# Query and key rows normed and rotated inside the stage of their products, branch products in two parts, 512 wide and 512-byte aligned operands

### What is the reference?

```python
p = modulate(x, norm1_g, shift, scale) @ w_in          # pool, q, k, v, rwkv, gates
q, k = rms_norm(q.reshape(L, 8, 64), q_norm_g), rms_norm(k.reshape(L, 8, 64), k_norm_g)
q, k = axial_rope(q, ang_r, ang_c), axial_rope(k, ang_r, ang_c)     # latent rows only for k
att = diff_attn(q, k, v)
merged = sum(sigmoid(gate[n]) * (branch[n] @ w_br[n]) for n in range(3))
x = x + mod[2] * (merged @ w_out)                      # a gated addition
x = x + mod[5] * hier_moe(modulate(x, ...))
# second block, twice: x = x + gate * (mix @ w_out); x = x + gate * (ffn @ ffn_down)
return rms_norm(x, final_norm)
```

### What was edited?

In the stage of the query, key and value products, ScalarE evicts the results. Each row tile of q and k is squared by ScalarE, summed by VectorE, rooted by ScalarE, and scaled and rotated by VectorE, at fixed visits of the stage's loop; the two stages behind it are gone. The branch products become three float32r matmuls each, their inputs are rounded within the stage (`own`), and their first weights are brought a stage ahead. The "N" products of seven stages (pool; query, key and value; the five gated additions) go from 256 to 512 wide, with fewer contraction rows in a step. The parts of inputs and weights are aligned to 512 bytes (the weights of one stage to 32). The gate rows are kept interleaved in DRAM and read by VectorE with a stride. Loads of rows come after the second step's weights. The last squares of the closing stage are one 512 wide tile.

```diff
-    return [ctx.enter_context(nc.sbuf_tensor(f"{name}_{nc.next_id()}", [P, k, tokens], F32R, side=side)) for name in ("leading", "rest")]
+    return [ctx.enter_context(nc.sbuf_tensor(f"{name}_{nc.next_id()}", [P, k, tokens], F32R, side=side, align_bytes=512)) for name in ("leading", "rest")]
...
-    return [(w_in[:, 2048:2048 + 256], 0, KD, 256), (w_in[:, 512:768], 0, KD, 256), (w_in[:, 0:256], 0, KD, 256),
-            (w_in[:, 3968:3968 + 256], 0, KD, 256), (a["w_out"][:, 0:256], 0, KD, 256),
+    return [(w_in[:, 2048:2048 + 256], 0, KD, 256), (w_in[:, 512:1024], 0, KD // 2, 512), (w_in[:, 0:512], 0, KD // 2, 512),
+            (w_in[:, 3968:3968 + 256], 0, KD, 256), (a["w_br"][0][:, 0:256], 0, KB, 256), (a["w_out"][:, 0:512], 0, KD // 2, 512),
...
-    steps = [(j, w, n, results, k0, min(k0 + size, kt)) for j, (w, n, results) in enumerate(jobs) for k0 in range(0, kt, size)]
+    bounds = [-(-kt * q // k_chunks) for q in range(k_chunks + 1)]
+    steps = [(j, w, n, results, k0, k1) for j, (w, n, results) in enumerate(jobs) for k0, k1 in zip(bounds, bounds[1:])]
...
-        leading, rest = [[ctx.enter_context(nc.sbuf_tensor(f"{name}_{nc.next_id()}", [P, size, width], F32R)) for _ in range(2 if split else 0)]
+        leading, rest = [[ctx.enter_context(nc.sbuf_tensor(f"{name}_{nc.next_id()}", [P, size, width], F32R, align_bytes=32 if whole is not None else 512)) for _ in range(2 if split else 0)]
...
+            def round_own(act, s):
+
+                x, hi, lo = own[s]
+                for k in range(kt):
+                    nc.scalar.copy(hi[:, k, :], x[:, k, :]).then_inc(own_rounded_sem, 1)
+
+            def part_own(dve, s):
+
+                x, hi, lo = own[s]
+                first = kt * sum(q < s for q in own)
+                for k in range(kt):
+                    dve.wait_ge(own_rounded_sem, first + k + 1)
+                    nc.vector.tensor_tensor(lo[:, k, :], x[:, k, :], hi[:, k, :].bitcast(F32), ALU.subtract).then_inc(own_parted_sem, 1)
...
+                        if of_visit is not None:
+                            of_visit(eng, ends[s] + i)
+                        if visited is not None:
+                            visited(eng, ends[s] + i, read_sem)
...
+    rows = [row for row, of in enumerate(GATE_ROWS) if of[0] == i]
+    for q, row in enumerate(rows):
+        chunk, kind = GATE_ROWS[row][1:]
+        nc.gpsimd.tensor_copy(m.gate_columns[:, q, :], m.mod[:, i, KD * chunk:KD * (chunk + 1), kind]).then_inc(m.gate_column_sem, 1)
+        m.gate_columns_made += 1
+    pool.wait_ge(m.gate_column_sem, m.gate_columns_made)
+    for q, row in enumerate(rows):
+        n = m.gate_run[row]
+        pool.dma_start(m.gate_dram[row].rearrange("(h p f) -> p h f", p=P, f=n), m.gate_columns[:, q, :].rearrange("p (h f) -> p h f", f=n)).then_inc(m.gate_kept_sem, 16)
+        m.gates_kept += 16
...
+class RowNorms:
+
+
+    def __init__(self, nc, m):
+        self.nc, self.m = nc, m
+        self.squared_sem, self.summed_sem, self.rooted_sem, self.turned_sem = [
+            nc.alloc_semaphore(name) for name in ("rows_squared", "rows_summed", "rows_rooted", "rows_turned")]
+        heads = lambda x, t: x[:, t, :].rearrange("p (n e) -> p n e", e=HD)
+        query, key = m.qk_gain[:, 0:HD], m.qk_gain[:, HD:2 * HD]
+        self.rows = [(heads(m.q, t), query, t) for t in range(NTL)] + [(heads(m.k, t), key, t - NTC if t >= NTC else None) for t in range(NT)]
+        result_at = [NTL + t for t in range(NTL)] + [2 * NTL + NT + t for t in range(NT)]
+        scaled_at = [9 + 2 * t for t in range(NTL)] + [18 + 2 * t for t in range(NT)]
+        self.squares_at = {v + 1: r for r, v in enumerate(result_at)}
+        self.sums_at = {v + 2: r for r, v in enumerate(result_at)}
+        self.roots_at = {v + 3: r for r, v in enumerate(result_at)}
+        self.scaled_at = {v: r for r, v in enumerate(scaled_at)}
+        self.chain = Chain(nc.vector, self.turned_sem)
+        self.sums = m.kT[:, 2, 0:80].rearrange("p (r n) -> p r n", n=8)
+        self.roots = m.kT[:, 2, 80:160].rearrange("p (r n) -> p r n", n=8)
+        self.rstd = m.kT[:, 2, 160:240].rearrange("p (r n) -> p r n", n=8)
+
+    def squares(self, r):
+        return self.m.qT[:, r % 4, :].rearrange("p (n e) -> p n e", e=HD)
+
+    def visited(self, eng, v, read_sem):
+        if eng is self.nc.scalar:
+            self.by_scalar(v, read_sem)
+        else:
+            self.by_vector(v)
+
+    def by_scalar(self, v, read_sem):
+        nc = self.nc
+        if v in self.roots_at:
+            r = self.roots_at[v]
+            nc.scalar.wait_ge(self.summed_sem, r + 1)
+            nc.scalar.activation(self.roots[:, r, :], self.sums[:, r, :], ACT.Sqrt).then_inc(self.rooted_sem, 1)
+        if v in self.squares_at:
+            r = self.squares_at[v]
+            nc.scalar.wait_ge(read_sem, r + 1)
+            if r >= 4:
+                nc.scalar.wait_ge(self.summed_sem, r - 3)
+            nc.scalar.activation(self.squares(r), self.rows[r][0], ACT.Square).then_inc(self.squared_sem, 1)
+
+    def by_vector(self, v):
+        nc, m, chain = self.nc, self.m, self.chain
+        if v in self.sums_at:
+            r = self.sums_at[v]
+            nc.vector.wait_ge(self.squared_sem, r + 1)
+            chain(nc.vector.tensor_reduce(self.sums[:, r, :], self.squares(r), AX, ALU.add))
+            nc.vector.tensor_scalar(self.sums[:, r, :], self.sums[:, r, :], 1.0 / HD, EPS, ALU.mult, ALU.add).then_inc(self.summed_sem, 1)
+        if v in self.scaled_at:
+            r = self.scaled_at[v]
+            x, gain, t = self.rows[r]
+            nc.vector.wait_ge(self.rooted_sem, r + 1)
+            chain(nc.vector.reciprocal(self.rstd[:, r, :], self.roots[:, r, :]))
+            chain(nc.vector.tensor_tensor(x, x, bc(self.rstd[:, r, :].unsqueeze(2), HD), ALU.mult))
+            chain(nc.vector.tensor_tensor(x, x, gain.unsqueeze(1).to_broadcast([P, 8, HD]), ALU.mult))
+            if t is not None:
+                spare = m.kT[:, r % 2, 0:512].rearrange("p (n e) -> p n e", e=HD)
+                turned = lambda y: y.rearrange("p n (a h e) -> p n a h e", a=2, h=2)
+                sin = m.rope_sin[:, t, :].rearrange("p (a h e) -> p a h e", a=2, h=2)
+                for h in range(2):
+                    chain(nc.vector.tensor_tensor(turned(spare)[:, :, :, h, :], turned(x)[:, :, :, 1 - h, :], sin[:, :, h, :].unsqueeze(1).to_broadcast([P, 8, 2, 16]), ALU.mult))
+                chain(nc.vector.tensor_tensor(x, x, m.rope_cos[:, t, :].unsqueeze(1).to_broadcast([P, 8, HD]), ALU.mult))
+                chain(nc.vector.tensor_tensor(x, x, spare, ALU.add))
 
 
...
-            jobs = [(a["w_in"][:, 512 + c:512 + c + 256], 256, [("N", t, 256) for t in range(NTC if c < 512 else 0, NT)])
-                    for c in range(0, 3 * 512, 256)]
+            jobs = [(a["w_in"][:, 512 + c:512 + c + 512], 512, [("N", t, 512) for t in range(NTC if c < 512 else 0, NT)])
+                    for c in range(0, 3 * 512, 512)]
 
             def evac(out, j, at, chain):
-                dst = (m.q, m.k, m.v)[j // 2][:, at[0] - (NTC if j < 2 else 0), 256 * (j % 2):256 * (j % 2 + 1)]
-                return nc.vector.tensor_copy(dst, out)
-
-            products(nc, m, jobs, hT_of(m), evac, "vector", split=True, width=256, side=modulation_tiles(m, a, 0, 16, 48))
-            head_norms(nc, m, [(m.q[:].rearrange("p t (n e) -> p (t n) e", e=HD), m.qk_gain[:, 0:HD]),
-                               (m.k[:].rearrange("p t (n e) -> p (t n) e", e=HD), m.qk_gain[:, HD:2 * HD])], HD, EPS)
-            heads = lambda x, t: x[:, t, :].rearrange("p (n e) -> p n e", e=HD)
-            rope(nc, m, [(heads(m.q, t), 8, t) for t in range(NTL)] + [(heads(m.k, NTC + t), 8, t) for t in range(NTL)])
+                return nc.scalar.copy((m.q, m.k, m.v)[j][:, at[0] - (0 if j else NTC), :], out)
+
+            normed_rows = RowNorms(nc, m)
+            products(nc, m, jobs, hT_of(m), evac, "scalar", banks=6, split=True, width=512, k_chunks=2, side=modulation_tiles(m, a, 0, 16, 48), visited=normed_rows.visited)
             transposes(nc, m, [([m.q[:, t, h * P:(h + 1) * P] for h in range(4)], m.qT[:, :, t * P:(t + 1) * P], None, None) for t in range(NTL)]
                        + [([m.k[:, t, h * P:(h + 1) * P] for h in range(4)], m.kT[:, :, t * P:(t + 1) * P], None, None) for t in range(NT)])
...
-        products(nc, m, [(a["w_in"][:, c:c + 256], 256, [("N", NTC + t, 256) for t in range(NTL)]) for c in (0, 256)], hT_of(m), evac, "scalar",
-                 split=True, width=256)
+            return nc.scalar.copy(m.u[:, at[0] - NTC, :], out)
+
+        products(nc, m, [(a["w_in"][:, 0:512], 512, [("N", NTC + t, 512) for t in range(NTL)])], hT_of(m), evac, "scalar",
...
-        products(nc, m, jobs, lambda k, t0, tn, j: branch[j // 4][:, k, t0:t0 + tn], evac, "vector", kt=KB, width=256, side=modulation_tiles(m, a, 1, 0, 16),
-                 early=first_rows, late=rows_landed(m))
-
-
```

(66 more changed lines are left out.)

54 lines of the change are left out of this document (25 added, 29 removed).

### Where does the old version spend its time?

One profiled execution on the slowest core, in us unless ns is written; L12 is line 12 of the kernel. 1 busy time (PEld: TensorE's weight loads), 2 busy tenths in 40 slices (PEclk: granted clock), 3 DMA queues, 4 the chain that ended last, 5 costly groups with the idle time before them and its releaser, 6 DMA issues. The chain is left out here.

```text
span 4074.7 us, 70734 instructions
## 1 busy us (share of the span) xinstructions
PE 3555.5 (87%) x31158; PEld 2833.6 (70%) x31158; DVE 1669.7 (41%) x2880; ACT 914.4 (22%) x1524; POOL 37.5 (1%) x40
## 2 busy tenths in 40 slices
PE   5969997776988899996989877899999978989998
PEld 3858995655846666554755846888879965577888
DVE  3654544372214211113444337444443354245543
ACT  2035531031301111112111133211122212323322
POOL 0000000000000000000000000000000000000000
PEclk8979997888999799998999988999999989999999
DMA  6130004402344599994531201143432110013322
GB/s 228 57 130 4 4 4 158 135 1 75 104 146 149 232 409 413 410 411 168 181 107 47 52 13 32 53 124 114 124 96 68 42 49 26 1 42 93 94 91 91
DMA packets 275844, 487.13 MB, mean 120 GB/s; under 512 B 12394, under 2 KB 191115, under 8 KB 266868
## 3 DMA queue, kind: packets, MB, share of 16 engines
q1 hardware_dynamic: 268468, 457.91, 32.5%
q0 software_dynamic: 1984, 16.81, 1.1%
q10 hardware_dynamic: 5120, 8.39, 0.6%
HBM read 453.68 MB, written 29.39 MB: 119 GB/s over the span
## 5 line engine op out<-in xcount | busy, mean ns | idle before, releaser
L373 PE MATMUL banks<-leading,w_rest 128*128 128x512 f32 (+2 forms) x1920 | 699.9, 365 | 65.6 <-DVE w_rest L312 65.6
L373 PE MATMUL banks<-rest,w_leading 128*128 128x512 f32 (+2 forms) x1920 | 691.1, 360 | 0.0
L373 PE MATMUL banks<-leading,w_leading 128*128 128x512 f32 (+2 forms) x1920 | 690.8, 360 | 0.0
L312 DVE TENSOR_TENSOR w_rest<-land,w_leading 128x1024 fp32r<-128x1024 f32 (+2 forms) x328 | 307.1, 978 | 449.5 <-ACT w_leading L299 449.5
L373 PEld LDWEIGHTS banks<-leading,w_rest 128*128 128x128 f32 (+1 forms) x1920 | 364.6, 190 | 136.3 <-DVE w_rest L312 52.5
L299 ACT CAST w_leading<-land 128x1024 fp32r<-128x1024 f32 (+2 forms) x328 | 263.2, 850 | 869.7 <-DMA land<-in_w_in 323.1
L373 PE MATMUL banks<-w_rest,leading 128*128 128x256 f32 (+3 forms) x1332 | 396.6, 298 | 53.1 <-DVE w_rest L312 53.1
L373 PEld LDWEIGHTS banks<-leading,w_leading 128*128 128x128 f32 (+1 forms) x1920 | 364.7, 190 | 59.0
L373 PEld LDWEIGHTS banks<-rest,w_leading 128*128 128x128 f32 (+1 forms) x1920 | 364.7, 190 | 57.6
L373 PE MATMUL banks<-w_leading,rest 128*128 128x256 f32 (+3 forms) x1332 | 391.8, 294 | 0.0
L373 PE MATMUL banks<-w_leading,leading 128*128 128x256 f32 (+3 forms) x1332 | 391.1, 294 | 0.0
(11 more groups left out here) (555 smaller groups left out, 5166.9 us busy)
## 6 DMA issues: line engine op xcount, KB each, us to landing
wg<-in_w_exp_gate SPq DMA_DIRECT2D x32, 2048.0 KB, 12.6
wu<-in_w_exp_up SPq DMA_DIRECT2D x32, 2048.0 KB, 14.7
wd<-in_w_exp_down SPq DMA_DIRECT2D x32, 2048.0 KB, 11.8
ws<-in_ada_w SPq DMA_DIRECT2D x96, 512.0 KB, 3.8
land<-in_w_in SPq DMA_DIRECT2D x41, 1024.0 KB, 5.6
land<-in_ffn_up SPq DMA_DIRECT2D x44, 512.0 KB, 5.3
land<-in_ffn_up SPq DMA_DIRECT2D x88, 256.0 KB, 3.3
land<-in_ffn_down SPq DMA_DIRECT2D x24, 768.0 KB, 4.3
```

The lines of the kernel that those rows point to most:

```text
L312: nc.vector.tensor_tensor(rest[s % 2][:, k0:k1, 0:n], slots[s % wslots][:, k0:k1, 0:n], leading[s % 2][:, k0:k1, 0:n].bitcast(F32), ALU.su ...
L373: mm = nc.tensor.matmul(bank_of(r, kind, at), lhsT, rhs, start=(k == 0 and q == 0), stop=(k == kt - 1 and q == len(each) - 1))
```

### What were the times without the change?

| | before |
|---|---|
| time, median of 3 runs (range) | 4074.56 us (4073.24 to 4076.42) |
| the profiled execution: its time, its span | 4076.78 us, 4074.7 us |
| granted TensorE clock, mean share of full speed | 0.927 |
| TensorE matmuls, busy | 3555.5 us, 87% of the span, 31158 instructions |
| TensorE weight loads, busy | 2833.6 us, 70% |
| VectorE busy | 1669.7 us, 41% |
| ScalarE busy | 914.4 us, 22% |
| DMA | 487.13 MB, mean 120 GB/s |

### Did it help?

The changed kernel takes 3950.87 us (median of 4 runs, 3950.24 to 3951.73) against 4073.9 us before, in the same call (4068.92 to 4076.42). The ratio is 0.97, with a 95% interval of 0.9683 to 0.9716: 123 us less.

What follows compares the result with a forecast made beforehand. The prediction took TensorE to bound the products. Its terms, 36 + 44 + 24 + 5 - 3 + 4 + 11 = 121 us saved, gave 3954 us, with a range of 3925 to 3982 us.

Steps and rivals of the forecast that it cites:

- the largest term: Query, key and value stage: VectorE's norm and rotation work fits between the weights there, so the whole gap goes, about 44 us.
- Wide matmuls: Seven stages: a pair of narrow matmuls costs 0.015 us more than one wide one; 2472 pairs, 36 us saved.
- Branch products: Branch stage: 91 us becomes 67 us in three parts, 24 us; 5 us of the first wait saved, 3 us given back.
- Alignment: Kind "T" matmuls: if alignment explains 0.233 against 0.227 us, some 3700 gain 22 us; half counted, 11 us.
- The shorter steps and the closing: Shorter first steps of stages and the shorter closing stage: 4 us saved together.
- The risk that the prediction named: Clock at 0.54: wide matmuls cost about 0.2 us more, 620 give back 121 us, near 4078 us; chance of slower 0.02.

### Why was the prediction right, and where its terms were off?

The prediction said 3954 us and the kernel took 3950.87 us. The mechanism of the largest term held. That the total came within 4 us is luck in part: two terms were too high, one was too low and one was left out, and these misses cancel.

**The main cause, 45.6 us of the 123 us, is the gap that the norm and rotation of queries and keys had left on TensorE.** The prediction read 44 us of VectorE work against 5 us of TensorE in a stretch of 50 us, and 29 us of VectorE work in the 120 us ahead of it, and concluded that all of it hides there. With this work alone put back in stages of its own, the kernel took 3996.47 us, 45.6 us more, and TensorE waited 44.8 us for it. With the change VectorE is busy 57 us in the product stage, and TensorE has no wait there but the 5.6 us for the first weights and one of 0.4 us, and the transposes behind it wait 0.5 us. The stage itself takes 117.2 us with that work in it and 117.0 us without. This step held.

**Wide matmuls: 36 us were counted for 2472 pairs of narrow ones; the term was too high.** With the five gated additions narrow again, 1992 of the pairs, the kernel took 3969.47 us, 18.6 us more, where 0.015 us a pair gives 30 us. The pairs themselves cost nearly what was counted: from first to last matmul the five stages take 489.8 us narrow and 461.3 us wide, 28.5 us or 0.014 us a pair. What was left out is the end of each stage, where TensorE is idle until the last result is evicted. Between the last matmul of a stage and the next one behind it, or the end, the wide kernel needs 0.8 us more in three stages, 1.0 us in the last and 2.8 us behind the first down projection, where VectorE takes 1.8 us for a wide result with its strided gate and falls behind TensorE. These are 6.3 us, which leaves 22 us; the rest is within the uncertainty of the 18.6 us. The pool stage and the query, key and value products were not tried alone.

**Branch products: 26 us were counted (24 for TensorE, 5 for the first weights, 3 given back); the term was too high.** With plain products put back the kernel took 3968.55 us, 17.7 us more, and 11 us of it lie in the branch stage. Between the two original traces the stretch from the last gate to the last branch result fell from 110.4 to 92.0 us, 18 us. Of it, TensorE's busy time fell by 17 us (98.65 to 81.64 us) and its waits by 2 us (10.4 to 8.2 us). TensorE's 24 us were 91 us of plain records less 67 us: the plain ones took 89.8 us, and the 288 matmuls in their place some 73 us, an estimate that gives the modulation pieces between them the same 9 us as before. Of the waits, the wait for the first weights went, and six waits for the weights' remainder came, 4.8 us the longest. Some 6 us of the 18 come from the order of loads alone, since plain products behind weights that are asked for ahead of the rows wait 4.6 us instead of 10.4 us.

**Alignment: 11 us were counted as half of a doubtful 22 us; the term was too low.** Without alignment the kernel took 3970.17 us, 19.3 us more, and the matmuls of the second up projection (kind "T": weights held, tokens moving) start 0.233 us apart instead of 0.227 us. The reason given was the alignment, without saying of which operand. With only the weights 32 bytes off in the second block the kernel took 3971.92 us, and the distance was 0.233 us both where they are held and where they move. Nearly all of the 22 us were there to be had. The count of some 3700 matmuls was too high, since the 576 of the gates' stage started 0.227 us apart before the change already; some 3100 that gain 0.0067 us give 21 us.

**The gate rows were not in the sum at all: 12 us.** The prediction took the new layout for a matter of VectorE's reads off the critical path. With the old layout the kernel took 3963.2 us, 12.3 us more: writes to DRAM in 4-byte elements hold up the weights that the same stage needs next, so that ScalarE waits 15.58 us for them instead of 7.86 us, and the stage's products take 6 us longer. In a second stage with such writes TensorE waits twice for weights, 11.4 us in all, instead of once for 5.5 us. The new layout came with a copy on GpSimd ahead of the writes, which was not tried apart. The rows that showed it were in the trace of the kernel before (a wait of 16.37 us at the same place, against 5.6 us as the usual landing time of these weights). In the Trainium skill, the page "DMA: Bandwidth & Descriptors", section "Specifications", states at least 512 B as the transfer size for full rate, and a read-modify-write below it. The trace agrees in direction, with runs that are all far below 512 B: eight writes of 4 KB each landed after a median of 8.8 us in 4-byte elements and 4.0 us in runs of 16 or 32 bytes.

The shorter steps and the closing were counted with 4 us. The closing gave 0.7 us by the traces (from the start of the last addition to the end of the span 12.8 us before and 12.1 us after), and the rest was not tried alone. The five parts undone one by one give 45.6 + 19.3 + 17.7 + 18.6 + 12.3 = 113.5 us of the 123 us. The other 9.5 us are within what the widths of the two untried stages and the order of loads may give, and within the uncertainty of the sum; none of them was measured alone.

The risk that the prediction named, a clock that falls under denser work, did not come: the granted clock is 0.98 in the 182 us of the first down projection at full load, and its mean rose from 0.927 to 0.933.

### What carries over to other kernels?

Look for stretches where TensorE is idle behind an engine that was half idle in the stage ahead; if the work can be cut to the stage's own results, the gap can come back whole, together with the clock that it cost, as it did here. Align the operands of a dense row of matmuls to 512 bytes on purpose: stages that asked for nothing ran at either distance. For the weights it was shown to matter whether they are held or move; for the inputs it was not tried alone. Look at every small DMA that shares a moment with a large one: the same 4 KB held up the weights in 4-byte elements and far less in runs of 16 or 32 bytes. And a total that comes out right doesn't clear its terms; only undoing the parts one by one does.

### What did the runs show of the hardware?

A float32r matmul of 512 columns starts 0.227 us after the last one at the full granted clock when the operands of this kernel lie on 512-byte boundaries, and 0.233 us after it when the weights lie 32 bytes past one. One of 256 columns starts after 0.120 us in the first down projection, with the alignment and before it.

VectorE pays for a stride in a float32 operand. These are the multiplication with the gate at a stride of 8 elements (kernel after) and at none (the layout undone):

```profile
L1976 DVE TENSOR_TENSOR t<-banks,gate x48: 1058/1125/1159, 1198.4 to 3935.6; 128x512 f32<-128x512 f32 x48
```

```profile
L1969 DVE TENSOR_TENSOR t<-banks,gate x48: 681/692/692, 1206.8 to 3948.6; 128x512 f32<-128x512 f32 x48
```

At a stride of 4 elements the expert layer's multiplication took 1.096 us instead of 0.692 us. In the Trainium skill, the page "SBUF — State Buffer", section "Door 1: The DMA port swizzle", describes lines of 16 bytes in SBUF and a penalty for each access that crosses to a new one. Strides of 16 and of 32 bytes, both one line or more per element, cost 0.40 and 0.43 us for 512 elements here, which agrees; a stride of just 4 elements is not free. Smaller strides were not run.

Two executions of nearly the same program can differ by 9.6 us in one stage through the clock alone: the second block's attention had a granted 0.93 in one profile and 1.00 in the others. A difference under 10 us between two single traces needs a look at the granted clock of each stage.
